# Output projection as seven products of quarters (Strassen's algorithm in Winograd's form) in place of eight

## The diff under test

With H cut into quarters A11, A12, A21, A22 (256 tokens by 1024) and W_out into B11, B12, B21, B22 (1024 by 1024), the seven products are A11 B11, S1 T1, S2 T2, S3 T3, A22 T4, A12 B21 and S4 B22, each of eight steps of 128 weight rows by 1024 columns: 7 x 8 x 4 x 3 = 672 products of 128x128 by 128x512. VectorE makes the sums of `h` (S1 to S4). GpSimd makes the sums of weights (T1 to T4, 32 tiles of 128x1024), in place in `chain`, from pieces that come through a ring of four. ScalarE and VectorE split the results into `hi` and `lo` as before. The products go to two sets of four PSUM banks in turn; ScalarE copies, or VectorE adds, each into quarters of `res`. GpSimd further sums rows of the result, multiplies them by `gate`, and applies gain and bias to the lower two token tiles; VectorE finishes the upper two. In the last product the four banks end one after the other. `x` comes in four parts. The diff, cut:

```diff
+A11_B11, S1_T1, S2_T2, S3_T3, A22_T4, A12_B21, S4_B22 = range(7)
+MID = D // 2
+HT = T // 2
+HK = KT // 2
+PIECES = {S1_T1: (0, 1), S2_T2: (1, 1), S3_T3: (0, 0), A22_T4: (1, 0), A12_B21: (1, 0), S4_B22: (1, 1)}
...
+        def bank(m, j):
+            if m % 2 == 0:
+                return acc[:, j, :]
+            return misc[:, :] if j == 3 else sc[:, j, :]
...
+            for i in range(HK):
+                wait_piece(piece_of(S1_T1, i))
+                pool.wait_ge(chain_in[i // 2], 16)
+                pool.wait_ge(lo_ready, step_of(A11_B11, i) + 1 + RAW_START)
+                pool.tensor_tensor(chain[:, i], ring(piece_of(S1_T1, i)), chain[:, i], ALU.subtract).then_inc(t_made, 1)
+            for i in range(HK):
+                wait_piece(piece_of(S2_T2, i))
+                pool.wait_ge(t_made, t_count(S1_T1, i))
+                pool.wait_ge(lo_ready, step_of(S1_T1, i) + 1 + RAW_START)
+                pool.tensor_tensor(chain[:, i], ring(piece_of(S2_T2, i)), chain[:, i], ALU.subtract).then_inc(t_made, 1)
+            for i in range(HK):
+                wait_piece(piece_of(S3_T3, i))
+                pool.wait_ge(t_made, t_count(S2_T2, i))
+                at = ring(piece_of(S3_T3, i))
+                pool.tensor_tensor(at, chain[:, i], at, ALU.subtract).then_inc(t_made, 1)
+            pool.wait_ge(m_added, 4)
+            pool.wait_ge(m_copied, 8)
+            for tok in range(2):
+                pool.tensor_tensor(row_of("C12", tok), row_of("C21", tok), row_of("C22", tok), ALU.add).then_inc(c_made, 1)
+            for i in range(HK):
+                wait_piece(piece_of(A22_T4, i))
+                pool.wait_ge(t_made, t_count(S3_T3, i))
+                pool.wait_ge(lo_ready, step_of(S2_T2, i) + 1 + RAW_START)
+                pool.tensor_tensor(chain[:, i], chain[:, i], ring(piece_of(A22_T4, i)), ALU.subtract).then_inc(t_made, 1)
+            pool.wait_ge(m_added, 8)
+            for tok in range(2):
+                pool.tensor_tensor(row_of("C22", tok), row_of("C22", tok), row_of("C21", tok), ALU.add).then_inc(c_made, 1)
+            def times_gate(name, q):
+                for tok in range(2):
+                    pool.tensor_tensor(row_of(name, tok), row_of(name, tok), gate[:, q * MID:(q + 1) * MID], ALU.mult
+                                       ).then_inc(c_gated, 1)
+            pool.wait_ge(c_made, 4)
+            times_gate("C22", 1)
+            times_gate("C12", 1)
+            pool.wait_ge(x_scaled, 1)
+            pool.wait_ge(c_gated, 4)
+            for tok in range(2):
+                pool.tensor_tensor(row_of("C12", tok), row_of("C12", tok), x_right[:, tok, :], ALU.add
+                                   ).then_inc(left_made, 1)
+            pool.wait_ge(m_added, 12)
+            times_gate("C21", 0)
+            pool.wait_ge(m_added, 16)
+            times_gate("C11", 0)
+            pool.wait_ge(ln_in, 32)
+            for n, t in enumerate((2, 3)):
+                pool.wait_ge(z_made, n + 1)
+                for c0 in (0, MID):
+                    pool.tensor_tensor(res[:, t, c0:c0 + MID], res[:, t, c0:c0 + MID], ln_g[:, c0:c0 + MID], ALU.mult
+                                       ).then_inc(normed, 1)
+                for e, c0 in enumerate((0, MID)):
+                    pool.wait_ge(normed, 4 * n + e + 1)
+                    pool.tensor_tensor(res[:, t, c0:c0 + MID], res[:, t, c0:c0 + MID], ln_b[:, c0:c0 + MID], ALU.add
+                                       ).then_inc(normed, 1)
+                pool.wait_ge(normed, 4 * n + 4)
+                pool.dma_start(out[t * P:(t + 1) * P, :], res[:, t, :]).then_inc(stored_late, 16)
+            pool.wait_ge(stored_late, 32)
...
+            def piece(m, i):
+                r = piece_of(m, i)
+                if r < SLOTS:
+                    f = O0 - SLOTS + (r - O0) % SLOTS
+                    sp.wait_ge(lo_ready, f + 1 + RAW_START)
+                else:
+                    before, e = (r - SLOTS) // HK + 1, (r - SLOTS) % HK
+                    if before in (S3_T3, A12_B21, S4_B22):
+                        sp.wait_ge(lo_ready, step_of(before, e) + 1 + RAW_START)
+                    else:
+                        sp.wait_ge(t_made, t_count(before, e))
+                row, col = PIECES[m]
+                k = row * HK + (LAST_ORDER[i] if m == S4_B22 else i)
+                sp.dma_start(ring(r), w_tail[k * P:(k + 1) * P, col * MID:(col + 1) * MID].rearrange(
+                    "p (a c) -> p a c", a=2)).then_inc(piece_in[r % SLOTS], 16)
...
+            for m in range(S1_T1, S4_B22 + 1):
+                for i in range(HK):
+                    piece(m, i)
+                    if (m, i) == (S2_T2, 3):
+                        sp.wait_ge(h_ready, KT + BASE)
+                        x_part(x_right[:, :, :], "C22", 1, 1)
+                    if (m, i) == (A12_B21, 4):
+                        sp.wait_ge(lo_ready, step_of(A22_T4, HK - 1) + 1 + RAW_START)
+                        x_part(x21[:, :, :], "C21", 1, 0)
+                    if (m, i) == (A12_B21, 5):
+                        sp.wait_ge(x_used, 2)
+                        x_part(x_right[:, :, :], "C12", 0, 1)
+                    if (m, i) == (A12_B21, 6):
+                        sp.dma_start(ln_g[:, :], ln_gain.broadcast_to([P, D])).then_inc(ln_in, 16)
+                    if (m, i) == (A12_B21, 7):
+                        sp.dma_start(ln_b[:, :], ln_bias.broadcast_to([P, D])).then_inc(ln_in, 16)
+                    if (m, i) == (S4_B22, 3):
+                        x_part(x11[:, :, :], "C11", 0, 0)
...
+            def out_hi(m, i):
+                f = step_of(m, i)
+                if m == A11_B11:
+                    act.wait_ge(chain_in[i // 2], 16)
+                    source = chain[:, i]
+                elif m in (S1_T1, S2_T2, A22_T4):
+                    act.wait_ge(t_made, t_count(m, i))
+                    source = chain[:, i]
+                else:
+                    r = piece_of(m, i)
+                    if m == S3_T3:
+                        act.wait_ge(t_made, t_count(m, i))
+                    else:
+                        act.wait_ge(piece_in[r % SLOTS], 16 * (r // SLOTS + 1))
+                    source = ring(r)
+                place = w_hi[:, f % SLOTS]
+                if m == S4_B22 and i < HK // 2:
+                    act.wait_ge(a_lo_ready, 2 * A12_B21 + 2)
+                    act.wait_ge(s_made, 6)
+                    place = w_end_hi[:, i]
+                elif m == S4_B22:
+                    act.wait_ge(half_done, f - 2 * SLOTS + 1 + BASE)
+                else:
+                    act.wait_ge(half_done, f - LEAD + BASE)
+                copy(place, source).then_inc(hi_ready, 1)
+            def hi_part(m, b):
+                if m == A11_B11:
+                    act.wait_ge(half_done, S0 + BASE)
+                    act.wait_ge(h_ready, 4 * (b + 1) + BASE)
+                if m >= 2:
+                    act.wait_ge(half_done, step_of(m - 1, 0) + BASE)
+                if m in (S1_T1, S2_T2, S4_B22, S3_T3):
+                    act.wait_ge(s_made, {S1_T1: 0, S2_T2: 2, S4_B22: 4, S3_T3: 6}[m] + b + 1)
+                copy(a_hi[:, m % 2, 4 * b:4 * b + 4, :], activations(m, b)).then_inc(a_hi_ready, 1)
+            def keep(m, name):
+                for j in range(4):
+                    if j < 3:
+                        act.wait_ge(m_full, 3 * m + j + 1)
+                    else:
+                        act.wait_ge(half_done, step_of(m + 1, 0) + BASE)
+                    copy(quarter_of(name, j // 2, j % 2), bank(m, j)).then_inc(m_copied, 1)
...
+            def out_lo(m, i):
+                f = step_of(m, i)
+                dve.wait_ge(hi_ready, f + 1)
+                source = chain[:, i] if m in (A11_B11, S1_T1, S2_T2, A22_T4) else ring(piece_of(m, i))
+                end = m == S4_B22 and i < HK // 2
+                dve.tensor_tensor(w_end_lo[:, i] if end else w_lo[:, f % SLOTS], source,
+                                  (w_end_hi[:, i] if end else w_hi[:, f % SLOTS]).bitcast(F32), ALU.subtract
+                                  ).then_inc(lo_ready, 1)
+            def lo_part(m, b):
+                dve.wait_ge(a_hi_ready, 2 * m + b + 1)
+                ks = slice(4 * b, 4 * b + 4)
+                dve.tensor_tensor(a_lo[:, m % 2, ks, :], activations(m, b), a_hi[:, m % 2, ks, :].bitcast(F32),
+                                  ALU.subtract).then_inc(a_lo_ready, 1)
+            def sums_of_h(m, b):
+                ks, late = slice(4 * b, 4 * b + 4), slice(HK + 4 * b, HK + 4 * b + 4)
+                if m == S1_T1:
+                    dve.wait_ge(h_ready, HK + 4 * b + 4 + BASE)
+                    ins = dve.tensor_tensor(s_in[:, ks, :], h[:, ks, HT:T], h[:, late, HT:T], ALU.add)
+                if m == S2_T2:
+                    dve.wait_ge(a_lo_ready, 2 * S1_T1 + b + 1)
+                    ins = dve.tensor_tensor(s_in[:, ks, :], s_in[:, ks, :], h[:, ks, 0:HT], ALU.subtract)
```

(286 more changed lines are left out.)

84 lines of the change are left out of this document (55 added, 29 removed).

## What the kernel has to compute

```python
mod = c @ w_mod + b_mod
shift, scale, gate = jnp.split(mod, 3, axis=-1)
u = x * (1.0 + scale[:, None, :]) + shift[:, None, :]
proj = u @ w_in                       # then attention (y_a) and convolution (y_b)
...
h = jax.nn.sigmoid(g_a) * (y_a @ w_proj_a) + jax.nn.sigmoid(g_b) * (y_b @ w_proj_b)
out = h @ w_out                       # 512 x 2048 by 2048 x 2048
r = (DEEPNORM_ALPHA * x + gate[:, None, :] * out).astype(jnp.float32)
mu = jnp.mean(r, axis=-1, keepdims=True)
var = jnp.mean(jnp.square(r - mu), axis=-1, keepdims=True)
y = (r - mu) * lax.rsqrt(var + NORM_EPS) * ln_gain.astype(jnp.float32) + ln_bias.astype(jnp.float32)
```

## Where the time went without the edit

| | before |
|---|---|
| median of 3 runs | 1495.69 us (1495.2 to 1496.32) |
| profiled execution, its time | 1494.71 us |
| profiled execution, its span | 1493.1 us |
| TensorE (PE) busy | 1469.0 us, 98% |
| VectorE (DVE) busy | 890.1 us, 60% |
| ScalarE (ACT) busy | 525.2 us, 35% |
| GpSimd (POOL) busy | 54.3 us, 4% |
| chain that ended last | PE 89%, DVE 6%, DMA 2% |
| HBM traffic | 149 GB/s over the span |

### Its profile

One profiled execution on the slowest core, in us unless ns is written; L12 is line 12 of the kernel. 1 busy time (PEld: TensorE's weight loads), 2 busy tenths in 40 slices (PEclk: granted clock), 3 DMA queues, 4 the chain that ended last, 5 costly groups with the idle time before them and its releaser, 6 DMA issues.

```text
span 1493.1 us, 18529 instructions
## 1 busy us (share of the span) xinstructions
PE 1469.0 (98%) x6632; PEld 1212.7 (81%) x6632; DVE 890.1 (60%) x1238; ACT 525.2 (35%) x764; POOL 54.3 (4%) x101
## 2 busy tenths in 40 slices
PE   6999999999999999999999999999999999999996
PEld 5888888888888888888888888888887888788885
DVE  7987852276584765847658486585335233534447
ACT  2334632343543435434354343542231212421120
POOL 0000000000001000010000100000000000000000
PEclk9999999999999999999999999999999999999999
DMA  9999533353535535355253552524522322463222
GB/s 361 393 322 320 197 120 93 92 151 90 162 91 169 152 87 162 91 169 156 83 162 91 169 159 80 162 92 148 198 85 85 113 84 87 159 261 112 84 85 113
DMA packets 213165, 223.47 MB, mean 150 GB/s; under 512 B 8577, under 2 KB 160513, under 8 KB 212353
## 3 DMA queue, kind: packets, MB, share of 16 engines
q1 hardware_dynamic: 200736, 176.72, 36.4%
q0 software_dynamic: 11280, 39.85, 8.6%
q10 hardware_dynamic: 1106, 6.32, 1.0%
HBM read 213.43 MB, written 9.44 MB: 149 GB/s over the span
## 4 chain that ended last, share of the span: by engine, by line
PE 89%; DVE 6%; DMA 2%; issue 2%; ACT 1%; DVEq 0%; ACTq 0%; POOLq 0%
PE acc L1445 28%; PE acc L1446 28%; PE acc L1447 28%; DVE mod_sum L919 3%; PE sc L1583 1%; DVE w_lo L892 1%; DMA raw<-in_w_in 1%; PE sc L1592 1%; PE sc L1503 0%; DVE act_lo L966 0%; DMA sig_b<-g_late 0%; DMA w_mod_in<-in_w_mod 0%; PE misc L1445 0%; PE misc L1447 0%; PE misc L1446 0%
## 5 line engine op out<-in xcount | busy, mean ns | idle before, releaser
L1445 PE MATMUL acc<-act_hi,w_hi 128*128 128x512 f32 x1344 | 529.0, 394 | 2.0 <-DVE act_lo L966 2.0
L1447 PE MATMUL acc<-act_hi,w_lo 128*128 128x512 f32 x1344 | 524.8, 390 | 0.0
L1446 PE MATMUL acc<-act_lo,w_hi 128*128 128x512 f32 x1344 | 524.7, 390 | 0.0
L570 ACT ACTIVATE w_hi<-raw 128x1024 fp32r<-128x1024 f32 (+2 forms) x258 | 268.0, 1045 | 701.0 <-PE acc L1447 540.6
L892 DVE TENSOR_TENSOR w_lo<-raw,w_hi 128x1024 fp32r<-128x1024 f32 x254 | 306.5, 1215 | 332.3 <-ACT w_hi L570 330.6
L1445 PEld LDWEIGHTS acc<-act_hi,w_hi 128*128 128x128 f32 x1344 | 252.9, 188 | 57.6 <-DVE act_lo L966 2.9
L1447 PEld LDWEIGHTS acc<-act_hi,w_lo 128*128 128x128 f32 x1344 | 252.8, 188 | 52.9
L1446 PEld LDWEIGHTS acc<-act_lo,w_hi 128*128 128x128 f32 x1344 | 253.0, 188 | 51.6 <-issue 0.2
L1445 PE MATMUL acc<-w_hi,act_hi 128*128 128x512 f32 x368 | 143.5, 390 | 0.0
L1447 PE MATMUL acc<-w_hi,act_lo 128*128 128x512 f32 x368 | 143.4, 390 | 0.0
L1446 PE MATMUL acc<-w_lo,act_hi 128*128 128x512 f32 x368 | 143.4, 390 | 0.0
(11 more groups left out here) (210 smaller groups left out, 1149.0 us busy)
## 6 DMA issues: line engine op xcount, KB each, us to landing
raw<-in_w_in SPq DMA_DIRECT2D x258, 256.0 KB, 5.7
raw<-in_w_tail SPq DMA_DIRECT2D x32, 1024.0 KB
raw<-in_w_in SPq DMA_DIRECT2D x25, 1024.0 KB
w_mod_in<-in_w_mod SPq DMA_DIRECT2D x32, 512.0 KB, 8.7
w_mod_in<-in_w_mod SPq DMA_DIRECT2D x16, 1024.0 KB, 7.8
gate_in<-in_w_mod POOLq DMA_DIRECT2D x32, 512.0 KB, 4.1
bias_w<-in_w_in POOLq DMA_DIRECT2D x48, 256.0 KB, 3.3
res<-in_x ACTq DMA_DIRECT2D x1, 4096.0 KB, 14.0
```

The costliest lines, as they stand in the source:

```text
L570: return act.activation(dst, src, ACT.Copy)
L1445: pe.matmul(dst, a_hi, b_hi, start=first, stop=False)
L1446: pe.matmul(dst, a_hi, b_lo, start=False, stop=False)
L1447: return pe.matmul(dst, a_lo, b_hi, start=False, stop=last)
```

## On the chip

New time over old: 1.0382, so slower.

| | after |
|---|---|
| median | 1552.51 us (1550.63 to 1555.61, 4 runs) |
| before, in the same comparison | 1495.45 us (1494.47 to 1496.32, 4 runs) |
| ratio | 1.0382, 95% interval 1.0369 to 1.0395 |
| profiled execution, its time and span | 1551.36 us, 1549.5 us |

What follows compares the result with a forecast made beforehand. The prediction took TensorE to bound the projection. A saving of 21.3 us, less 5 us idle and 8.5 us of later work, left about 8 us less: 1487.5 us, range 1481 to 1498.

Steps and rivals of the forecast that it cites:

- Seven quarter products take 21.3 us off TensorE: Projection on TensorE: eight quarter products are 768 products, 170.7 us; seven are 672, 149.3 us, so 21.3 us less.
- VectorE needs about 17 of the 21.3 us of a quarter product, enough: VectorE beside each product: 1.2 us per 128x1024 residual, 0.7 us per 128x512 pass, about 17 us, fitting within 21.3.
- GpSimd takes about 2.4 us for a sum: GpSimd's 54 sums and products of 128x1024: 2.4 us each, double VectorE's 1.2 us, with weights expected in time.
- About 5 us of idle TensorE before the last quarter product: Before the last product: VectorE's residuals for weights 4 to 7 stand behind a late-gated lower-left quarter, about 5 us idle.
- The work after the last product grows from 11.4 to some 20 us: After TensorE's end: adding, gatings, x and statistics precede the last banks' passes, so 11.4 us becomes some 20 us.
- GpSimd taking 3.5 us for a sum: Strongest way to a slower kernel: 54 operations take 189 us, time about 1502 us; slower as a whole given 0.15.

## Review

### Why the prediction was wrong

It said 1487.5 us (1481 to 1498), faster with a chance of 0.78; the kernel takes 1552.5 us, 57 us more than before.

The main cause: while GpSimd computes, VectorE's instructions with two operands in SBUF wait for it, and GpSimd for them. A residual of 128x1024 (the `lo` part of weights or activations, which VectorE subtracts) takes 1.22 us with GpSimd idle or filling, and up to 3.4 us with GpSimd adding. With all of GpSimd's arithmetic replaced by fills of about the same length that read nothing, and everything else kept, the kernel took 1499.1 us: 53.4 of the 57 us of loss go with GpSimd's arithmetic, whose reads the fills leave out. The Trainium skill, "SBUF — State Buffer", section "Who interferes with whom", states it: a VectorE instruction with two SBUF inputs contends with a GpSimd instruction that reads SBUF, and not with one that only writes it. The traces agree in both halves (3.4 against 1.22 us, and 1.22 us beside fills).

From spans and timelines of the profiled executions, the first TensorE product of the projection, the end of its last one, and what is left of the span:

| kernel | time, us | products, us | after them, us |
|---|---|---|---|
| before, 768 products | 1495.5 | 1307.5 to 1481.7 = 174.2 | 11.4 |
| the change, 672 | 1552.5 | 1307.3 to 1519.8 = 212.5 | 29.7 |
| GpSimd's 32 sums of weights as fills | 1517.7 | 1306.4 to 1487.0 = 180.6 | 29.7 |
| all 54 operations of GpSimd as fills | 1499.1 | 1307.2 to 1474.1 = 166.9 | 24.3 |
| 52 of the 54 cut to 8 columns | 1484.7 | 1306.3 to 1469.4 = 163.1 | 12.5 |
| sums of weights on VectorE | 1527.8 | 1306.7 to 1496.5 = 189.8 | 28.8 |

The steps, one by one (told in short, not word for word):

- "Seven quarter products take 21.3 us off TensorE": right for TensorE's own work. At the 174.2 / 768 = 0.227 us of the kernel before (0.222 had been read from a window), 96 products are 21.8 us.
- "VectorE needs about 17 of the 21.3 us of a quarter product, enough": this step failed. Its 1.2 us came from a kernel in which GpSimd did no arithmetic, and was carried over to one in which the two engines overlap. With eight sums of 2.2 us on GpSimd beside a quarter product, and each in turn with a residual, the two engines' times add up: 17 + 18 = 35 us, as an estimate, where 21.3 were to be had. The first four quarter products took 28.7, 31.2, 22.8 and 31.0 us, and 21.8 each with the sums of weights as fills. All seven took 60 us more than 672 x 0.227 = 152.4; of these, 32 go with the sums of weights as fills and 14 more with the rest as fills. TensorE stood idle for 35.8 of the 60 us; the other 24 are products at a lower granted clock (0.90 on average, 1.00 before).
- "GpSimd takes about 2.4 us for a sum": right for a sum alone (2.35 us for one at the end), and without use, since it seldom ran alone: 3.0 to 3.3 us in the means. The Trainium skill, "GPSIMD Engine Reference", section 3.1 Elementwise, gives 4497 ns for twice the length, half of which would be 2.25 us (an estimate); the trace's lone one agrees.
- "About 5 us of idle TensorE before the last quarter product", behind a quarter of the result that GpSimd gates late: too small, and for another reason. With 52 of GpSimd's operations cut to 8 columns, so that little collides and no gating is long, 163.1 - 152.4 = 10.7 us are left, 7.2 of them idle. Between 1440 and 1452 us TensorE is busy for 5.4 of 12 us; the chain there goes through the transfers of the last weights and VectorE's statistics.
- "The work after the last product grows from 11.4 to some 20 us": it grew to 29.7. One of VectorE's normalisations lasted 9.65 us beside four of GpSimd's operations with gain and bias. VectorE was also late already: it came to the first of the last four banks 3.8 us before TensorE's end, and 10.4 us before it with the operations on 8 columns, where 12.5 us remain after the last product. With all 54 operations as fills 24.3 us remain; about 6 of them, after the last store has landed, show no instruction and no transfer, and what they are stays open.
- "GpSimd taking 3.5 us for a sum" was named as the way to a slower kernel (1502 us), and the sums did take 3.0 to 3.3 us. The mechanism was another one: GpSimd's own pace is not what bound. With fills of 2.44 us in place of its operations the kernel took 1499.1 us, with operations on 8 columns 1484.7, so that their length costs at most 14.4 us. What TensorE waited for was VectorE's residuals, and VectorE was busy without a pause where GpSimd was not (22.00 against 16.6 of the 22 us from 1440 to 1462).

Had the two engines' times been put in one line (17 + 8 x 2.4 = 36 us a quarter product where TensorE needs 21.3), the estimate would have been some 60 us more for the four quarter products with sums, against 21.3 us gained. That gives the right sign but is too much: those four took 113.8 us, 26.7 more than with the sums of weights as fills, since not every sum met a residual.

### What to carry to other kernels

Work on GpSimd is not free beside a VectorE that is busy with two-operand instructions from SBUF: as an upper estimate, add the two engines' times as if they were one engine. Here the same sums on VectorE (1527.8 us) beat the same sums on the "idle" GpSimd (1552.5 us). What GpSimd can have beside a busy VectorE is writing (fills of 128x1024 took 0.958 us in every group, and residuals 1.22 us beside them), and what VectorE can have beside a busy GpSimd is an instruction with one operand in PSUM (0.62 us each for additions of 128x512, with GpSimd adding).

With little collision left, the gain is still smaller than the count of products says: with GpSimd's operations cut to 8 columns, which leaves out nearly all of their arithmetic, the kernel took 1484.7 us, 11 us under the kernel before, where 96 products are 21.8.

### What had not been expected of the hardware

- In the products the two engines took turns, one instruction each; at the end four of GpSimd's operations went ahead one after the other while one instruction of VectorE lasted 9.65 us. Why they did not take turns there stays open.
- GpSimd suffers as well: sums cut to 8 columns cost it 1.2 us on average beside residuals, and 0.2 us where VectorE leaves room.
- TensorE's granted clock fell only where it had waited: 0.82 to 0.95 on average in stretches of 20 or 22 us with waits (part of them at 1.2 GHz in place of 2.4), 1.00 from 1374 to 1396 us where weights came in time, and 1.00 throughout the first four quarter products once the sums of weights were fills. Right after a wait of 2.6 us, from 1331.6 to 1335.3 us, it was 0.56, with a product every 0.42 us in place of 0.227. So a wait for weights can cost twice: once as idle time, and again in the products behind it. Not every wait did: with all of GpSimd's operations as fills TensorE was idle for 3.8 of the 44 us from 1396 to 1440, and the clock stayed at 1.00.
